# Five DRAM-to-DRAM state copies issued one stage later, and all sixteen described in 2 KB rows

**Profiler page.** The page is one execution under the profiler, slowest core; times in us unless marked ns, Lnnn a source line. Parts: engine busy times, 40 slices in busy tenths (PEclk is TensorE's granted clock), DMA queues, the critical chain, the costliest instruction groups (busy, mean ns, idle before and its releaser), DMA issues.

```text
span 2396.1 us, 38221 instructions
## 1 busy us (share of the span) xinstructions
PE 2155.5 (90%) x13433; PEld 1770.8 (74%) x13433; DVE 1458.1 (61%) x3054; ACT 882.5 (37%) x1327; POOL 392.2 (16%) x393
## 2 busy tenths in 40 slices
PE   7998986667677889998999789999999999999996
PEld 7997774434443359955768679989999989989985
DVE  4252332222222247689989577777877777777777
ACT  3224644433333122233646423333333333333332
POOL 0011000000000000000000243333333333333320
PEclk9999987878788899999999999999999999999998
DMA  4226986888888311133446789999999999999982
GB/s 134 90 91 211 333 293 206 299 292 297 290 290 297 99 35 54 36 101 99 166 164 252 286 322 324 314 316 306 315 312 305 312 314 315 318 313 316 313 290 73
DMA packets 224542, 568.64 MB, mean 237 GB/s; under 512 B 18305, under 2 KB 96802, under 8 KB 221762
## 3 DMA queue, kind: packets, MB, share of 16 engines
q1 hardware_dynamic: 175186, 328.19, 41.4%
q0 software_dynamic: 49264, 239.23, 28.2%
HBM read 528.68 MB, written 105.12 MB: 265 GB/s over the span
## 4 chain that ended last, share of the span: by engine, by line
PE 73%; SPq 8%; DVE 8%; DMA 4%; issue 3%; ACT 3%; POOL 0%; DVEq 0%; ACTq 0%
PE psum L2103 21%; PE psum L2094 16%; PE psum L406 7%; PE psum L1598 5%; PE psum L1877 5%; PE psum L2084 3%; SPq L938 3%; SPq L936 3%; PE psum L1900 3%; PE psum L1458 2%; DMA sample<-in_cache_v_sb_dram 1%; SPq L587 1%; DVE gate_table L1826 1%; PE psum L738 1%; PE psum L726 1%
## 5 line engine op out<-in xcount | busy, mean ns | idle before, releaser
L2103 PE MATMUL psum<-expert_parts 128*128 128x512 f32 x2304 | 552.4, 396 | 0.8 <-DVE expert_parts L2222 0.8
L2103 PEld LDWEIGHTS psum<-expert_parts 128*128 128x128 f32 x2304 | 428.5, 189 | 87.7 <-DVE expert_parts L2222 1.8
L2094 PE MATMUL psum<-h_parts,expert_parts 128*128 128x384 f32 x2304 | 444.1, 341 | 2.9 <-DVE expert_parts L2217 1.5
L2094 PEld LDWEIGHTS psum<-h_parts,expert_parts 128*128 128x128 f32 x2304 | 402.8, 189 | 10.8 <-issue 1.8
L2164 ACT ACTIVATE expert_parts<-peer 128x1024 fp32r<-128x1024 f32 x128 | 135.8, 1061 | 360.0 <-PE psum L2103 332.6
L2217 DVE TENSOR_TENSOR expert_parts<-psum,expert_parts 128x512 fp32r<-128x512 f32 x192 | 132.7, 691 | 147.9 <-ACT expert_parts L2158 147.9
L2260 DVE SCALAR_TENSOR_TENSOR kept<-experts,kept 128x1024 f32<-128x1024 f32 x160 | 204.8, 1280 | 9.4 <-DMA experts<-in_peer_v_dram,kept 4.1
L2069 POOL DMA_INDIRECT experts<-in_peer_v_dram,kept x160 | 181.5, 1134 | 70.1 <-issue 47.5
L1877 PE MATMUL psum<-h_whole,gate_table 128*128 128x384 f32 x512 | 181.4, 499 | 10.5 <-ACT gate_table L1929 10.5
L406 PE MATMUL psum<-projection_parts 128*128 128x256 f32 (+1 forms) x1440 | 173.4, 282 | 3.8 <-DVE projection_parts L512 3.8
L406 PEld LDWEIGHTS psum<-projection_parts 128*128 128x128 f32 (+1 forms) x1440 | 169.5, 174 | 5.9 <-issue 3.9
(11 more groups left out here) (283 smaller groups left out, 2896.9 us busy)
## 6 DMA issues: line engine op xcount, KB each, us to landing
peer<-in_peer_v_dram SPq DMA_DIRECT2D x128, 512.0 KB, 5.2
peer<-in_peer_u_dram SPq DMA_DIRECT2D x96, 512.0 KB, 5.5
sample<-in_cache_k_sb_dram SPq DMA_DIRECT2D x128, 256.0 KB, 4.5
sample<-in_cache_v_sb_dram SPq DMA_DIRECT2D x128, 256.0 KB, 3.0
gates_dram<-gate_table SPq DMA_DIRECT2D x12, 2048.0 KB, 7.1
experts<-gates_dram SPq DMA_DIRECT2D x32, 768.0 KB, 6.7
out_dram<-in_state_k_win_dram POOLq DMA_DIRECT2D x6, 4088.0 KB, 82.0
out_dram<-in_state_v_win_dram POOLq DMA_DIRECT2D x5, 4088.0 KB, 82.1
```

The lines of the kernel that those rows point to most:

```text
L2094: last = pe.matmul(bank(6)[:, 0:ND], lhsT=u_t[s][:, a, k, :], rhs=h1_r[:, b, k, 0:ND], start=(k == 0 and n == 0), stop=(k == KD - 1 and n ...
L2103: last = pe.matmul(bank(2 * t + half), lhsT=weight[s][:, a, t * P:(t + 1) * P], rhs=v_r[s][:, b, half * 512:(half + 1) * 512], start=(firs ...
```

**Old kernel.**

| what | before |
|---|---|
| median of 3 runs | 2394.16 us (2392.17 to 2395.36) |
| the profiled execution: its own time, its span | 2397.96 us, 2396.1 us |
| TensorE busy, share of the span | 2155.5 us, 90% |
| VectorE, ScalarE, GpSimd busy | 61%, 37%, 16% |
| queue q0 (GpSimd's): packets, MB, share of 16 DMA engines | 49264, 239.23 MB, 28.2% |
| queue q1 (SyncE's): packets, MB, share of 16 DMA engines | 175186, 328.19 MB, 41.4% |
| from 468 to 687 us (decode turns with copies): DMA share, granted TensorE clock | 0.88, 0.80 |

**Reference program.**

```python
kc = jnp.concatenate([state_k_win, kd_s], axis=1)   # (8, 2048 + 4, 8, 64)
vc = jnp.concatenate([state_v_win, vd_s], axis=1)
outs_s, lses_s = dilated_sample(qd_s, kc, vc, n_buf)
...
mixed = jnp.concatenate([o_sb, o_dil], axis=-1) @ w_out
h1 = layer_norm(DN_ALPHA * x + mixed, ln1_g, ln1_b)
...
return (..., kc[:, n_buf + T - keep_s:], vc[:, n_buf + T - keep_s:])   # keep_s = 2048
```

**Patch.** The five copies that were issued in the decode turns are issued by GpSimd at the start of the output-projection stage, all twenty pieces in a row with no wait between them; the queries' stage follows that one. All sixteen copies are described as rows of 512 elements in two outer dimensions instead of one flat run: 73 rows that lie 28 rows apart (7 in a piece), and that for each of the 28 (7) offsets. The bytes copied are the same.

```diff
-        MOVED, PIECES = 11, 4
+        MOVED, PIECES, STRIDE = 11, 4, 73
 
         def move_state(pool, n, piece=0, pieces=1):
             b = n // 2
             to, frm = ((k_win_sample, state_k_win), (v_win_sample, state_v_win))[n % 2]
-            size = (WIN - DT) * DH // pieces
+            size = (WIN - DT) // pieces
             at = piece * size
-            pool.dma_start(to[b].rearrange("w h d -> (w h d)")[at:at + size],
-                           frm[b].rearrange("w h d -> (w h d)")[DT * DH + at:DT * DH + at + size])\
+            pool.dma_start(to[b].rearrange("w h d -> w (h d)")[at:at + size, :].rearrange("(a g) c -> g a c", a=STRIDE),
+                           frm[b].rearrange("w h d -> w (h d)")[DT + at:DT + at + size, :].rearrange("(a g) c -> g a c", a=STRIDE))\
                 .then_inc(sem("window_moved"), 16)
...
                 pool.tensor_copy(q_page.rearrange("p (h t) -> p h t", h=H), q_s["sb"][:, :, b * DT:(b + 1) * DT])\
                     .then_inc(sem("q_page_ready"), 1)
-                if 1 <= b <= 2 * DB - MOVED:
-                    for piece in range(PIECES):
-                        pool.wait_ge(sem("quad_scored"), QUADS * b + piece + 2)
-                        move_state(pool, MOVED + b - 1, piece, PIECES)
...
                 sp.dma_start(wq_sb[g], wq_g[g]).then_inc(sem(f"w_in_{g}"), 16)
+
+        @part("pool")
+        def _(pool):
+            for n in range(MOVED, 2 * DB):
+                for piece in range(PIECES):
+                    move_state(pool, n, piece, PIECES)
```

**After the run.** Faster: a run takes 0.78% less time than it did.

| what | before | changed |
|---|---|---|
| median | 2394.76 us (4 runs, 2392.17 to 2399.73) | 2377.68 us (4 runs, 2373.14 to 2378.64) |
| ratio to before | | 0.9922, 95% interval 0.9902 to 0.9943 |
| span of the profiled execution | 2396.1 us | 2376.8 us |
| prompt attention ends at | 365.5 us | 374.2 us |
| decode attention lasts | 442.9 us | 401.4 us |

The change makes the kernel 17.1 us faster by the medians, 0.8%. The stages of the two profiled executions differ by +8.7, -41.5, +17.7 and -4.1 us. The boundaries are the ends of the stages' last drains.

A forecast was written before the change was run, and what follows sets the result against it. Decode was taken to be bound by page and window loads and SyncE's issue of them, sharing DMA engines with the copies. Terms -36.6 + 6 + 1 = -29.6 us gave 2365 us, range 2350 to 2390 us.

The forecast's parts named there:

- 7 us back: Behind decode and in prompt attention: 6 us for TensorE waiting on disturbed loads plus 1 us for the first eleven copies.
- Five turns fall to 46.7 us each, 36.6 us in all: Decode turns 1 to 5: without copies they take about 233.7 us instead of 270.3, 36.6 us less.
- The yardstick: Decode turn 6: loads as much as turns 1 to 5 but carries no copy, and takes 46.7 us.
- The copies cost because they share the DMA engines; taking them away brings the gain: Decode attention: copies share DMA engines with page and window loads; removing them from five turns saves 36.6 us.
- What they disturb behind decode are the norm rows and query weights, 6 us: Output projection: moved copies disturb loads of norm rows and first query weights; TensorE waits in turn, 6 us.
- keep GpSimd about 17 us, and it has nothing else to do: Output projection: issuing twenty pieces, at 0.88 us per 512 rows, occupies the otherwise idle GpSimd about 17 us.
- Five copies need 65 us: Output projection: at 320 GB/s the five moved copies need about 65 us, from 808 to some 875 us.
- The first eleven copies run 1 us longer: Prompt attention: the first eleven copies, in 2 KB rows, may run a little longer, 1 us.
- 10 us of room: End of prompt attention: the first eleven copies had ended some 10 us before decode.
- 2 KB rows move at half the speed: DRAM-to-DRAM copies: first eleven last 287 us, moved five delay loads some 40 us; about 2420 us; slower given 0.12.

**Why the prediction was right, and what in it was wrong.**

The measured 2377.7 us lies inside the range of 2350 to 2390 us that was given, 13 us above the likeliest value of 2365 us, and faster was the likeliest outcome. The main cause of the measured outcome is that the decode turns got rid of flat copies: the five turns that carried them fell from 270.3 to 228.5 us, 41.8 us, and 26.4 us of that was given back at the ends of two stages (8.7 and 17.7 us), where every engine now waited for GpSimd's drain (the instruction with which it joins the meeting at a stage's end, and which lasts until its copies have landed).

That the total lies in the range is in part luck. The forecast took 36.6 us off the turns and put 7 us back; the runs show 41.5 us off decode and 26.4 us put back. The range of 40 us was wide enough for the 19 us of loss that the sum had left out, and 5 us more gain in decode and 4 us from the part behind, which scatters by as much, made up for some of it.

- **Five turns fall to 46.7 us each, 36.6 us in all.** Right, and somewhat small: 41.8 us. The yardstick, a turn with the same loads and no copy, was good (45.7 us a turn afterwards).
- **The copies cost because they share the DMA engines; taking them away brings the gain.** Half the story. With the copies left in the turns and only described in 2 KB rows, the five turns took 240.7 us and the kernel was 0.7% faster (ratio 0.9934, interval 0.9913 to 0.9956). So 29.6 of the 41.8 us were the price of the flat form, and only 12.2 us what the same bytes cost there as rows. Beside flat copies SyncE's load issues in the five turns took 119.1 us in all, beside rows 80.0, without copies 76.6.
- **What they disturb behind decode are the norm rows and query weights, 6 us.** Wrong in the mechanism. The wait for the norm rows went from 5.6 to 5.9 us. The loss was 17.7 us, from the drain with which GpSimd joins the meeting at the stage's end; the drain ended at 862.0 us, just behind the landing of the last copy at 861.7. With GpSimd left out of that one meeting the stage took 68.3 us, as before the change, with the copies still running beside it. With the moved copies as flat runs the mechanism did come about: VectorE waited 21.4 us for the norm rows and the stage took 83.4 us instead of 68.8. The step that failed is that twenty pieces "keep GpSimd about 17 us, and it has nothing else to do": the issue was counted, the landing behind it, and who waits for that, was not. It was in sight: the copies were reckoned to land at some 875 us, and the stage ended at 877.
- **Five copies need 65 us.** Too short: they took from 775.9 to 861.7 us, 85.8 us, and as flat runs in the same place 69.8 us. With rows GpSimd stopped for 44.1 us behind thirteen of the twenty pieces, until all of these had landed, and then issued the rest. The reading under the 65 us was a little short too: 143.6 us is the time of the eleventh copy alone, issued at 215.9 us; all eleven took from 211.0 to 359.5 us, 148.5 us, which gives 310 GB/s and 68 us for five.
- **The first eleven copies run 1 us longer.** The stage ended 8.7 us later. A like stop (82.3 us behind six copies) and the row form let GpSimd's drain end at 374.2 us instead of 360.9. Before, it ended 4.6 us ahead of the other engines and cost nothing; the prediction had reckoned with 10 us of room, and had not counted the drain as a thing that others wait for. With these eleven as flat runs again prompt attention ended at 361.4 us, by the engines' own work, which in the kernel before ended at 365.5, so 8.7 us is good to some 4 us.
- **2 KB rows move at half the speed.** This way to a slower kernel did not come about: the first eleven copies took 162.0 us instead of 148.5, stop included. Between two landings ahead of the stop lay 13.7 us on average, where flat copies took 13.4, so the rows themselves moved nearly as fast there; the landing behind the stop came 18.9 us after the one ahead of it.

The two parts of the change do not add up. The move alone, with flat runs, came to a ratio of 0.9891 (interval 0.9867 to 0.9916) and the rows alone to 0.9934, where both together had 0.9922 (0.9902 to 0.9943). The intervals of the move alone and of both overlap, so that the rows made the moved copies worse is not shown by the times. Beside the moved flat runs VectorE waited 21.4 us for the norm rows and the stage took 83.4 us; beside the moved rows the drain made it 86.5 us.

**What to carry to other kernels.**

Before transfers are moved into a stage with idle DMA time, look who waits at its end: an engine that only issues them can hold all others if it drains there and the transfers have not landed. Where a bulk copy runs beside latency-bound loads, try its description first: in rows of 2 KB the same bytes cost the decode turns here 12 us where flat runs cost 42. Put a term of the sum on the landing of what is moved, not only on its issue and on the loads beside it.

**What the runs showed of the hardware that was not expected.**

- The drain of GpSimd's sequencer waited for its own copies to land: after issues that took some 5 us it lasted 145.4 us in the kernel before (215.5 to 360.9 us, the last copy landed at 359.5), and 61.9 us behind the moved flat pieces (to 833.5 us, the last landed at 832.7). Behind rows it ended 0.3 us after the last landing (862.0 and 861.7 us).
- With rows GpSimd's issue stopped in mid-sequence, for 80.6 to 82.9 us behind six copies of 2044 rows (three kernels) and for 41.4 to 44.1 us behind thirteen pieces of 511 rows (three kernels), and with flat runs never. In all six cases it went on 0.5 to 0.7 us after the last copy issued by then had landed: not when there was room for one more, but when all were through. With the pieces of 511 rows spread over the decode turns it did not stop. Thirteen pieces were the mark also where the first eleven copies had been flat. The Trainium skill, DMA: Bandwidth & Descriptors, SWDGE vs HWDGE vs iDMA, says that GpSimd writes the descriptors of its transfers into rings in on-chip memory; a ring without room would fit the stop, but no run here shows the ring, and what sets the mark (12,264 rows in one case, 6,643 in the other) was not tried and stays open.
- GpSimd issued a flat copy or piece in some 0.49 us, 511 rows in 0.88 us and 2044 rows in 1.21 us.
- In the five turns the granted TensorE clock, a mean over stretches at 2.4 GHz and at 1.2 GHz, was 0.80 with flat copies (TensorE busy 69% of the window), 0.86 with rows (74%) and 0.87 without copies (76%). Its busy time for the same 1889 matmuls fell with it from 186.4 to 177.1 and 173.1 us.
